# 96 slots per expert instead of 128 in a mixture-of-experts stage

## The chip, the cores and the metric

The kernel runs on one core of one Trainium2 chip, as one launch. The metric is the device time in microseconds (us) of that launch, the median of several runs. Profiles are of one execution each; their times are counted from the start of the span, the time between the first and the last instruction. Engines are named as in the profile: PE is TensorE (PEld its weight loads), DVE is VectorE, ACT is ScalarE, POOL is GpSimd, SP is SyncE, whose work here is to issue transfers.

## The reference

Two residual layers over 512 tokens of width 1024. Each has a token mixer (neighbourhood attention in layer 0, differential attention in layer 1), and then a mixture of 16 SwiGLU experts, of which each token uses two. Only the second half matters here:

```python
DEPTH, SEQ, D_MODEL = 2, 512, 1024
N_EXPERTS, TOP_K_INNER, D_EXPERT = 16, 2, 512
...
def hierarchical_moe(h, wr_g, br_g, wr_e, br_e, w_gate, w_up, w_down):
    ...
    g_p, g_idx = lax.top_k(g_prob, 1)                # one of 4 groups
    e_l, e_idx = lax.top_k(e_in, TOP_K_INNER)        # two of its 4 experts
    gate = jax.nn.softmax(e_l, axis=-1) * g_p
    expert = g_idx * EXPERTS_PER_GROUP + e_idx
    ...
    def expert_block(args):
        xb, e = args
        hid = jax.nn.silu(xb @ w_gate[e]) * (xb @ w_up[e])
        return hid @ w_down[e]
```

The results of an expert are weighted by the token's gate and added to the token's row. All inputs are float32. There are 1024 assignments of tokens to experts per layer, 64 per expert on average; how many an expert gets depends on the data.

## The kernel before

Each engine has its own instruction stream, written out by hand, and the streams meet through semaphores. Per layer the order is: projections to q, k and v, attention, output projection, router, experts, sums.

**Slots.** The router (VectorE with a few small TensorE matmuls) gives each token its two experts and its rank among the tokens of each. An expert has P = 128 slots; the token of rank r sits in slot r. From rank and expert, `hits` (512 columns of 0 and 1 per choice, L1637) and eight matmuls (L2161) make `tok_row`, the list of token rows by slot and expert. Empty slots hold a row number out of range, which the gather leaves out. A count over 128 for any expert (`fullest`, read by every engine at the end of the layer) starts a general path, which takes the tokens beyond in MORE = 3 further rounds of 128 rows for every expert.

**One expert.** GpSimd gathers the expert's rows from `h_rows` in DRAM into `xg`, [slots, 1024] (L814; L817 for the first). TensorE turns them in eight transposes (`transpose_x`, L2179) into PSUM banks 4 and 5. ScalarE copies that to `xT`, rounded to a shorter float (`xT_high`, L1209), and VectorE takes the rest, exact value less rounded one, to `xT_low` (L1646). Every product of two float32 matrices is made of three matmuls of such parts: high by high, high by low, low by high. `up` (L2195) does the gate and the up projection, each 8 x 3 matmuls with 128 tokens as the stationary operand and 512 weight columns moving. silu (ScalarE, L1181) and product (VectorE, L1651) give `hid`; four transposes turn it (`transpose_hid`, L2203), it is split in two again (L1203, L1656), and `down` (L2220) does 4 x 2 x 3 matmuls. ScalarE weights the result by the gates of the slots (`results`, L1188) and writes it to `y_rows` in DRAM (L1191), one block of 128 rows per expert.

TensorE's order in the steady state is fixed: gate(e), up(e), transpose_x(e+1), down(e-1), transpose_hid(e).

**Weights.** The weights of an expert are six units of 1 MB. SP loads them (L624) into a ring of two experts, each unit as soon as TensorE has used the one that lay there (`unit_used`). ScalarE makes the rounded part (L1160), VectorE the rest (L1548).

**End of a layer.** The results of experts 0 to 13 (`GATHERED`) come back from `y_rows`: once the write of expert 13 has landed, GpSimd issues eight indirect transfers that add rows of `y_rows` to `x` (L828), two for each of four tiles of 128 tokens. Tokens of other experts fetch a row of zeros (`ZERO_ROW`). The results of experts 14 and 15 stay on the chip and are added by matmuls with `picks` (L2300), and `last_add` (L1782) puts it all into `x`. The next layer, or the output, starts from there.

Attention uses operands with 64 partitions (L1956: 64 rows of the array) and the router some with 32 columns (L1874); these are not part of the change.

Of the kernel before, what the change touches and what calls it, by code (L numbers as in the profile page):

```python
# [16 lines left out]
P = 128  # L17
# [25 lines left out]
MORE = BLOCKS - 1  # L43
FAR_ROW = 1 << 20
GATHERED = NE - 2
ZERO_ROW = GATHERED * P
# [27 lines left out]
for _name, _w in [("ident", P), ("before", P), ("ones", P), ("iota", P), ("first_row", NE), ("falling4", 4),  # L74
                  ("falling16", 16), ("token", TT), ("mask", 512),
                  ("fold", 20)]:
    CONST[_name] = (_at, _at + _w)
    _at += _w
# [3 lines left out]
def constants():  # L82
# [11 lines left out]
    part("first_row")[:] = P * np.arange(NE)  # L94
# [85 lines left out]
def build(nc, x_in, gain_cols, ffn_g, na_qkv, na_o, na_qg, na_kg, na_rpb, df_qkv, df_o, df_qg, df_kg,  # L180
          lq1, lk1, lq2, lk2, subln_g, rel_bias, rg_w, rg_b, re_w, re_b, w_gate, w_up, w_down,
          const_in, bucket_in, out):
    with ExitStack() as ctx:
# [56 lines left out]
        xT_low_at = sb_with_twin("xT_low", [P, KD, P])  # L240
# [86 lines left out]
        xT = work[:, 1024:2048].rearrange("p (k n) -> p k n", k=KD)  # L327
# [4 lines left out]
        hidT = work[:, 3072:3584].rearrange("p (k n) -> p k n", k=KF)  # L332
        y_sb = work[:, 3584:4608]
        hidT_low = work[:, 4608:5120].rearrange("p (k n) -> p k n", k=KF)
        hits = [hits_all[:, a] for a in range(2)]
        hits_over = [rounded(first_hi[:, 1024 + 512 * a:1536 + 512 * a]).rearrange("p (t n) -> p t n", t=TT) for a in range(2)]
        picks = [rounded(first_hi[:, 512 * i:512 * i + 512]).rearrange("p (t n) -> p t n", t=TT) for i in range(2)]
# [4 lines left out]
        def xT_pair(e):  # L342

            if isinstance(e, int) and e == 1:
                return [first_hi[:, a:a + D].rearrange("p (k n) -> p k n", k=KD) for a in (0, D)]
            return xT, xT_low

        def hid_pair(e):

            if isinstance(e, int) and e == NE - 1:  # L350
                return [work[:, a:a + FE].rearrange("p (k n) -> p k n", k=KF) for a in (1024, 1536)]
# [26 lines left out]
        def y_part(i, part):  # L378

            return down_hi[:, i, part * D:(part + 1) * D]  # L380
# [32 lines left out]
        def bank(b, w=CH):  # L413
            return psum[:, b, 0:w]

# [113 lines left out]
        def _(sp):  # L529
# [64 lines left out]
            for layer in range(2):  # L594
# [58 lines left out]
                with sp.If(fullest(sp, layer) > P):  # L653
# [19 lines left out]
        def _(pool):  # L673
# [86 lines left out]
            for layer in range(2):  # L760
# [47 lines left out]
                def gather(e):  # L808
                    if not isinstance(e, int):
                        pool.wait_ge(x_turned, e * 2 + 2 * NE * layer)  # L810
                    pool.tensor_copy(tok_one[:], tok_row[:, bass.ds(e, 1)]).then_inc(pool_step, 1)  # L811
# [5 lines left out]
                pool.indirect_dma_start(xg, None, h_rows, bass.IndirectOffsetOnAxis(ap=tok_row[:, 0:1], axis=0),  # L817
# [14 lines left out]
                with pool.If(fullest(pool, layer) > P):  # L832
# [28 lines left out]
        def _(act):  # L861
# [110 lines left out]
            for layer in range(2):  # L972
# [206 lines left out]
                def silu_of(e):  # L1179
                    act.wait_ge(unit_used, nth(GATE, e) + (done + 2))  # L1180
                    act.activation(silu, bank(0), ACT.Silu).then_inc(silu_ready, 1)  # L1181

                def results(e):
# [3 lines left out]
                    for n in range(2):  # L1187
                        act.activation(y_sb[:, n * CH:(n + 1) * CH], bank(2 + n), ACT.Copy,  # L1188
# [1143 lines left out]
```

## Time and profile before

| | us |
|---|---|
| median of 3 runs | 1234.43 |
| lowest, highest | 1230.85, 1236.85 |
| the profiled execution | 1234.09 |
| its span | 1231.9 |
| of it, TensorE busy | 1154.6 (94%) |
| VectorE busy | 842.1 (68%) |
| ScalarE busy | 765.3 (62%) |
| GpSimd busy | 259.2 (21%) |

The two expert stages take about 260 us each (from 313 to 577 us and from 923 to 1187 us). The mean granted TensorE clock over the span is 0.970 of the full 2.4 GHz. A matmul's record is longer than the distance to the next one's start, since matmuls are pipelined: the pace is read from starts, or from the chain of waits, and not from the record's length.

### The profile page before, as it was taken

How to read it: one execution, taken by the hardware profiler on the slowest of the kernel's cores; microseconds unless marked ns; L12 is line 12 of the kernel's file. 1: busy time of each engine (PE TensorE's matmuls, PEld its weight loads, DVE VectorE, ACT ScalarE, POOL GpSimd, SP SyncE). 2: the span in 40 equal slices, each digit the busy share in tenths (PEclk: the TensorE clock that was granted, in tenths of full speed). 3: DMA queues.
4: the chain of work that ended last, by engine and by line, in shares of the span. 5: the costliest groups of instructions: out<-in, count | busy, mean ns of one | idle time of the engine just before them, and what ended most of it. 6: DMA issues, size and time to landing. Idle time of an engine off the chain costs nothing.

```text
span 1231.9 us, 17215 instructions
## 1 busy us (share of the span) xinstructions
PE 1154.6 (94%) x5900; PEld 927.8 (75%) x5900; DVE 842.1 (68%) x1065; ACT 765.3 (62%) x1013; POOL 259.2 (21%) x248
## 2 busy tenths in 40 slices
PE   6999999896999999999899998998969999999995
PEld 5788766585788888888788885666858888888884
DVE  3533176546799888988633325887377999888982
ACT  5534376616397887788444535786255877887771
POOL 1604465002021001100500071321021111101113
PEclk9999999897899999999999999999979999999998
DMA  9642233075699999998943230100837999999969
GB/s 296 183 152 81 85 105 90 9 272 201 211 374 395 398 394 381 396 378 315 201 156 135 93 143 16 46 30 8 329 152 276 379 385 398 395 395 376 394 230 203
DMA packets 130886, 291.23 MB, mean 236 GB/s; under 512 B 14488, under 2 KB 20776, under 8 KB 130832
## 3 DMA queue, kind: packets, MB, share of 16 engines
q1 hardware_dynamic: 113552, 253.07, 56.8%
q0 software_dynamic: 7072, 17.34, 6.1%
q10 hardware_dynamic: 10208, 20.11, 4.2%
q8 instruction: 33, 0.54, 0.2%
q14 instruction: 21, 0.17, 0.0%
HBM read 277.35 MB, written 21.52 MB: 243 GB/s over the span
## 4 chain that ended last, share of the span: by engine, by line
PE 84%; DMA 6%; DVE 4%; ACT 3%; issue 2%; POOL 1%; SPq 0%; ACTq 0%; POOLq 0%; DVEq 0%
PE psum L1852 29%; PE psum L2195 27%; PE psum L2220 12%; DMA x<-y_rows,slot_of 3%; PE psum L2179 2%; PE psum L2048 2%; PE psum L1984 2%; PE psum L1889 1%; PE psum L1956 1%; PE psum L2064 1%; PE psum L1968 1%; PE psum L2055 1%; PE psum L1824 1%; PE psum L2203 1%; DMA y_rows<-work 1%
## 5 line engine op out<-in xcount | busy, mean ns | idle before, releaser
L2195 PE MATMUL psum<-ring_rounded,work_rounded 128*128 128x512 f32 x480 | 188.3, 392 | 0.0
L1852 PE MATMUL psum<-ring_rounded,hT_rounded 128*128 128x512 f32 x448 | 171.4, 395 | 4.5 <-DVE h_rounded L1314 4.5
L1852 PE MATMUL psum<-work_rounded,hT_rounded 128*128 128x512 f32 x448 | 175.6, 392 | 0.0
L1852 PE MATMUL psum<-work_rounded,h_rounded 128*128 128x512 f32 x416 | 162.4, 390 | 0.0
L2220 PE MATMUL psum<-down_hi_rounded,work_rounded 128*128 128x512 f32 x480 | 156.0, 395 | 0.0
L1548 DVE TENSOR_TENSOR ring_rounded<-ring,down_hi_rounded 128x2048 fp32r<-128x2048 f32 x60 | 134.8, 2287 | 28.7 <-ACT down_hi_rounded L1160 28.7
L1548 DVE TENSOR_TENSOR ring_rounded<-ring,hT_rounded 128x2048 fp32r<-128x2048 f32 x64 | 143.8, 2283 | 0.0
L1548 DVE TENSOR_TENSOR ring_rounded<-ring,h_rounded 128x2048 fp32r<-128x2048 f32 x64 | 143.6, 2282 | 0.0
L1160 ACT ACTIVATE h_rounded<-ring 128x2048 fp32r<-128x2048 f32 x64 | 119.4, 1918 | 10.1 <-PE psum L2195 5.7
L1299 DVE SCALAR_TENSOR_TENSOR ring_rounded<-ring,small,work_rounded 128x512 fp32r<-128x512 f32 x88 | 61.7, 764 | 87.6 <-ACT work_rounded L903 87.6
L1160 ACT ACTIVATE hT_rounded<-ring 128x2048 fp32r<-128x2048 f32 x64 | 118.9, 1905 | 0.0
L811 POOL COPY tok_one<-tok_row 128x1 int32 x30 | 31.1, 1037 | 405.6 <-PE psum L2179 405.6
L1160 ACT ACTIVATE down_hi_rounded<-ring 128x2048 fp32r<-128x2048 f32 x60 | 111.3, 1907 | 0.0
L2195 PEld LDWEIGHTS psum<-ring_rounded,work_rounded 128*128 128x128 f32 x480 | 91.1, 190 | 18.1
L2220 PEld LDWEIGHTS psum<-down_hi_rounded,work_rounded 128*128 128x128 f32 x480 | 90.2, 188 | 17.8
L1852 PEld LDWEIGHTS psum<-ring_rounded,hT_rounded 128*128 128x128 f32 x448 | 85.2, 191 | 22.2 <-DVE h_rounded L1314 4.8
L2220 PE MATMUL psum<-ring_rounded,work_rounded 128*128 128x512 f32 x256 | 99.8, 390 | 0.0
L1852 PEld LDWEIGHTS psum<-work_rounded,hT_rounded 128*128 128x128 f32 x448 | 84.4, 188 | 19.3 <-issue 1.9
L903 ACT ACTIVATE work_rounded<-ring,small 128x512 fp32r<-128x512 f32 x88 | 56.3, 714 | 64.9 <-issue 59.8
L2195 PE MATMUL psum<-h_rounded,work_rounded 128*128 128x512 f32 x240 | 93.6, 390 | 0.0
L2195 PE MATMUL psum<-h_rounded,xT_low_rounded 128*128 128x512 f32 x240 | 93.5, 390 | 0.0
L1852 PEld LDWEIGHTS psum<-work_rounded,h_rounded 128*128 128x128 f32 x416 | 78.2, 188 | 16.3
(227 smaller groups left out, 2168.8 us busy)
## 6 DMA issues: line engine op xcount, KB each, us to landing
ring<-in_moe_w_gate SPq DMA_DIRECT2D x64, 1024.0 KB, 10.7
ring<-in_moe_w_up SPq DMA_DIRECT2D x64, 1024.0 KB, 12.4
ring<-in_moe_w_down SPq DMA_DIRECT2D x64, 1024.0 KB, 12.7
y_rows<-work ACTq DMA_DIRECT2D x28, 512.0 KB, 6.8
ring<-in_na_w_qkv SPq DMA_DIRECT2D x12, 1024.0 KB, 9.5
ring<-in_diff_w_qkv SPq DMA_DIRECT2D x12, 1024.0 KB, 7.4
ring<-in_na_w_o SPq DMA_DIRECT2D x4, 1024.0 KB, 6.2
h_rows<-h ACTq DMA_DIRECT2D x8, 512.0 KB, 4.9
```

The costliest lines, as they stand in the source:

```text
L811: pool.tensor_copy(tok_one[:], tok_row[:, bass.ds(e, 1)]).then_inc(pool_step, 1)
L903: act.activation(rounded(w_hi_of(layer, c, b)[:, at]), half_chunk(layer, s, b)[:, at], ACT.Copy, scale=gain_col[:, layer, 4 * b + k:4 * b ...
L1160: act.activation(rounded(hi_unit(kind, b, e)), raw_unit(layer, odd, kind, b), ACT.Copy).then_inc(unit_hi, 1)
L1299: dve.scalar_tensor_tensor(rounded(raw), raw, gain_col[:, layer, 4 * b + k:4 * b + k + 1], read_rounded(w_hi_of(layer, c, b)[:, at]), ALU. ...
L1548: dve.tensor_tensor(rounded(raw), raw, read_rounded(hi_unit(kind, b, e)), ALU.subtract).then_inc(unit_split, 1)
L1824: ins = pe.transpose(psum[:, to, k * P:(k + 1) * P], x[:, t, at:at + P], ident)
L1852: ins = pe.matmul(bank(b0 + t), rounded(l), rounded(r[:, k, :]), start=b == 0 and k == 0 and n == 0, stop=b == 1 and k == 3 and n == 2)
L1984: ins = pe.matmul(psum[n * HD:(n + 1) * HD, 7, tiles[0] * P:tiles[0] * P + w], na_v[:, m, k, n * HD:(n + 1) * HD], na_pT[:, n, at:at + w], ...
L2048: pe.matmul(bank((4, 2)[t % 2] + c), qk[at:at + HD, 0, t * P:(t + 1) * P], qk[at:at + HD, 1, :], start=True, stop=True).then_inc(scores_fu ...
L2179: ins = pe.transpose(psum[:, 4 + b, k * P:(k + 1) * P], xg[:, at:at + P], ident)
L2195: ins = pe.matmul(bank(to), rounded(l[:, k, :]), rounded(r), start=k == 0 and n == 0, stop=k == KD - 1 and n == 2)
L2220: ins = pe.matmul(bank(to + n), rounded(l[:, k, :]), rounded(r), start=k == 0 and m == 0, stop=k == KF - 1 and m == 2)
```

## The change

An expert has 96 slots. The tiles that have slots as rows (`xg`, `silu`, `hid`, `y_sb`, `picks`, the halves of the last two results) use 96 of the 128 partitions. The tiles of turned rows (`xT`, `xT_low`, `hidT`, `hidT_low`) and `hits` have 96 columns per block instead of 128. Blocks of `y_rows` have 96 rows. The general path starts at a count over 96 and has MORE = 4 rounds of 128 rows, on views of their old size (`xT_over`, `hidT_over`). The number of instructions outside the general path stays.

```diff
-MORE = BLOCKS - 1
+SLOTS = 96
+MORE = -(-(SEQ - SLOTS) // P)
-ZERO_ROW = GATHERED * P
+ZERO_ROW = GATHERED * SLOTS
...
-    part("first_row")[:] = P * np.arange(NE)
+    part("first_row")[:] = SLOTS * np.arange(NE)
+    part("tile_row")[:] = P * np.arange(TT)
...
-        xT_low_at = sb_with_twin("xT_low", [P, KD, P])
+        xT_low_at = sb_with_twin("xT_low", [P, KD, SLOTS])
...
+        xT_over = work[:, 1024:2048].rearrange("p (k n) -> p k n", k=KD)
+        xT = work[:, 1024:1024 + KD * SLOTS].rearrange("p (k n) -> p k n", k=KD)
+        hidT = work[:, 3072:3072 + KF * SLOTS].rearrange("p (k n) -> p k n", k=KF)
+        hits = [hits_all[:, a, :, 0:SLOTS] for a in range(2)]
...
+        def slots(b, w=CH):
+            return psum[0:SLOTS, b, 0:w]
...
-                    pool.indirect_dma_start(xg, None, h_rows, bass.IndirectOffsetOnAxis(ap=tok_one[:, 0:1], axis=0),
+                    pool.indirect_dma_start(xg[0:SLOTS], None, h_rows,
+                                            bass.IndirectOffsetOnAxis(ap=tok_one[0:SLOTS, 0:1], axis=0),
...
-                with pool.If(fullest(pool, layer) > P):
+                with pool.If(fullest(pool, layer) > SLOTS):
...
-                    act.activation(silu, bank(0), ACT.Silu).then_inc(silu_ready, 1)
+                    act.activation(silu[0:SLOTS], slots(0), ACT.Silu).then_inc(silu_ready, 1)
...
-                    act.dma_start(y_rows[bass.ds(e * P, P)], y_sb).then_inc(y_written, 16)
+                    act.dma_start(y_rows[bass.ds(e * SLOTS, SLOTS)], y_sb[0:SLOTS]).then_inc(y_written, 16)
...
-                    dve.tensor_tensor(hits[a], iota.unsqueeze(1).to_broadcast([P, TT, P]), bc(rank_of[:, a], P),
+                    dve.tensor_tensor(hits[a], iota[:, 0:SLOTS].unsqueeze(1).to_broadcast([P, TT, SLOTS]), bc(rank_of[:, a], SLOTS),
...
-                        dve.tensor_tensor(rounded(low), bank(4 + b), read_rounded(high), ALU.subtract).then_inc(xT_ready, 1)
+                        dve.tensor_tensor(rounded(low), bank(4 + b, 4 * SLOTS), read_rounded(high), ALU.subtract).then_inc(xT_ready, 1)
...
-                            ins = pe.transpose(psum[:, 4 + b, k * P:(k + 1) * P], xg[:, at:at + P], ident)
+                            ins = pe.transpose(psum[:, 4 + b, k * SLOTS:(k + 1) * SLOTS], xg[0:SLOTS, at:at + P], ident[0:SLOTS, 0:SLOTS])
...
-                            ins = pe.matmul(bank(to), rounded(l[:, k, :]), rounded(r),
+                            ins = pe.matmul(slots(to), rounded(l[:, k, :]), rounded(r),
...
-                        ins = pe.transpose(psum[:, 1, k * P:(k + 1) * P], hid[:, k * P:(k + 1) * P], ident)
+                        ins = pe.transpose(psum[:, 1, k * SLOTS:(k + 1) * SLOTS], hid[0:SLOTS, k * P:(k + 1) * P], ident[0:SLOTS, 0:SLOTS])
```

The token-list matmuls (L2161, L2169), `down`, the splits and the copies are changed in the same way.

## Rows read from the trace of the kernel before

**Rows 1.** Busy us of PE, PEld, DVE, ACT, POOL; granted clock, DMA share, GB/s.
```profile
323.00:576.00 253.00, 253.00 (x1203) 210.73 (x1202) 227.25 (x155) 203.05 (x171) 30.37 (x28) 1.00 1.02 380
```

**Rows 2.** The chain of waits through one expert: start, length, engine and line.
```profile
446.39 0.87 PE psum L2179 x8
447.27 5.46 PE psum L2220 x24
452.73 0.44 PE psum L2203 x4
453.17 10.92 PE psum L2195 x48
```

**Rows 3.** Transfers of gate weights, 330 to 365 and 540 to 575 us: median to landing.
```profile
ring<-in_moe_w_gate SPq DMA_DIRECT2D x4, 1024.0 KB, 8.7
...
ring<-in_moe_w_gate SPq DMA_DIRECT2D x2, 1024.0 KB, 17.3
```

**Rows 4.** Timeline of SP and ScalarE: the issue of a gate unit, its next use.
```profile
456.11 0.37 SPq L624 DMA_DIRECT2D ring<-in_moe_w_gate  x1
...
476.51 1.90 ACT L1160 ACTIVATE hT_rounded<-ring 128x2048 fp32r<-128x2048 f32 x1
```

**Rows 5.** The chain of waits from token list to first matmul, layer 0.
```profile
304.42 1.89 PE psum L2161 x8
...
307.48 5.11 DMA work<-h_rows,tok_row
...
312.72 1.10 PE psum L2179 x4
...
313.85 0.60 ACT work_rounded L1209
...
314.48 0.70 DVE xT_low_rounded L1646
```

**Rows 6.** The chain of waits behind the experts: the write of expert 13, both layers.
```profile
578.17 4.80 DMA y_rows<-work
...
1188.91 6.50 DMA y_rows<-work
```

**Rows 7.** GpSimd's DMA queue from 955 to 970 us: packets, MB, share.
```profile
q0 software_dynamic: 144, 0.34, 5.8%
```

**Rows 8.** Weight loads by shape: rows * columns of the stationary operand, busy, mean ns.
```profile
L2195 PEld LDWEIGHTS psum<-h_rounded,work_rounded 128*128 128x128 f32 x240 | 45.1, 188 | 9.3
...
L2203 PEld LDWEIGHTS psum<-cst,work 128*128 128x128 f32 x128 | 16.0, 141 | 4.2
...
L1874 PEld LDWEIGHTS psum<-hT,wr 128*32 128x32 f32 x128 | 3.0, 109 | 1.1 <-issue 0.7 <-DVE x L1582 0.3
```

**Rows 9.** Busy time by stage as in rows 1, at the first expert's start.
```profile
312.00:318.00 6.00, 4.72 (x15) 3.77 (x16) 3.84 (x4) 1.19 (x2) 1.22 (x2) 0.50 0.03 7
```

**Rows 10.** Timeline of TensorE in that stretch; these matmuls are five apart.
```profile
315.81 0.63 PE L2195 MATMUL psum<-ring_rounded,work_rounded 128*128 128x512 f32 x1
...
317.95 0.63 PE L2195 MATMUL psum<-first_hi_rounded,work_rounded 128*128 128x512 f32 x1
```

**Rows 11.** Timeline of the weight loads of the first transposes.
```profile
312.69 0.18 PEld L2179 LDWEIGHTS psum<-cst,work 128*128 128x128 f32 x1 [1.08 <-issue]
...
312.75 0.22 PEld L2179 LDWEIGHTS psum<-cst,work 128*128 128x128 f32 x1
...
312.96 0.23 PEld L2179 LDWEIGHTS psum<-cst,work 128*128 128x128 f32 x1
```

**Rows 12.** Groups of instructions by shape: count, busy us, mean ns, idle before.
```profile
L1548 DVE TENSOR_TENSOR ring_rounded<-ring,hT_rounded 128x2048 fp32r<-128x2048 f32 x64 | 143.8, 2283 | 0.0
...
L1160 ACT ACTIVATE hT_rounded<-ring 128x2048 fp32r<-128x2048 f32 x64 | 118.9, 1905 | 0.0
```

**Rows 13.** Timeline of TensorE in attention: a 128-row matmul, then 64-row ones.
```profile
143.62 0.39 PE L1852 MATMUL psum<-work_rounded,h_rounded 128*128 128x512 f32 x1
143.93 0.70 PE L1956 MATMUL psum<-qkT 64*128 64x256 f32 x4
```

More of the change, by code:

```diff
@@ L73 @@
 _at = 0
-for _name, _w in [("ident", P), ("before", P), ("ones", P), ("iota", P), ("first_row", NE), ("falling4", 4),
+for _name, _w in [("ident", P), ("before", P), ("ones", P), ("iota", P), ("first_row", NE), ("tile_row", TT), ("falling4", 4),
                   ("falling16", 16), ("token", TT), ("mask", 512),
@@ L350, in hid_pair @@
             if isinstance(e, int) and e == NE - 1:
-                return [work[:, a:a + FE].rearrange("p (k n) -> p k n", k=KF) for a in (1024, 1536)]
+                return [work[:, a:a + KF * SLOTS].rearrange("p (k n) -> p k n", k=KF) for a in (1024, 1536)]
             return hidT, hidT_low
@@ L378, in y_part @@
         def y_part(i, part):
[L380 removed]
+            return down_hi[0:SLOTS, i, part * D:(part + 1) * D]
         def hi_unit(kind, b, e):
@@ L652, in _ @@
                     load(1, 0, qkv_use(1, 0, 0), cols(qkv_w[1], 0), KD)
-                with sp.If(fullest(sp, layer) > P):
+                with sp.If(fullest(sp, layer) > SLOTS):
                     sp.wait_ge(unit_used, UNITS * (layer + 1))
@@ L1245, in _ @@
                 y_high(1, 6)
-                with act.If(fullest(act, layer) > P):
+                with act.If(fullest(act, layer) > SLOTS):
                     act.wait_ge(y_written, 16 * GATHERED * (layer + 1) + 16)
@@ L1650, in hidden @@
                     dve.wait_ge(unit_used, nth(UP, e) + (done + 2))
-                    dve.tensor_tensor(hid, silu, bank(6), ALU.mult).then_inc(hid_ready, 1)
+                    dve.tensor_tensor(hid[0:SLOTS], silu[0:SLOTS], slots(6), ALU.mult).then_inc(hid_ready, 1)
                 def hidT_lower(e):
@@ L1735, in _ @@
                 y_low(1, 6)
-                with dve.If(fullest(dve, layer) > P):
+                with dve.If(fullest(dve, layer) > SLOTS):
                     further = mo[layer]
@@ L2160, in _ @@
                     for t in range(TT):
-                        ins = pe.matmul(bank(6, NE), hits[a][:, t, :], tok_hot[a][:, t, :],
+                        ins = pe.matmul(slots(6, NE), hits[a][:, t, :], tok_hot[a][:, t, :],
                                         start=a == 0 and t == 0, stop=a == 1 and t == TT - 1)
@@ L2168, in _ @@
                     for t in range(TT):
-                        ins = pe.matmul(bank(7, NE), hits[a][:, t, :].bitcast(F32), gate_hot[a][:, t, :],
+                        ins = pe.matmul(slots(7, NE), hits[a][:, t, :].bitcast(F32), gate_hot[a][:, t, :],
                                         start=a == 0 and t == 0, stop=a == 1 and t == TT - 1)
@@ L2254, in _ @@
                 down(NE - 1, 1, first=True, to=6)
-                with pe.If(fullest(pe, layer) > P):
+                with pe.If(fullest(pe, layer) > SLOTS):
                     further = mo[layer]
@@ L2278, in _ @@
                                 for k in range(KD):
-                                    ins = pe.matmul(bank(n), xT[:, k, :], w_over_of[layer][:, n, k * CH:(k + 1) * CH],
+                                    ins = pe.matmul(bank(n), xT_over[:, k, :], w_over_of[layer][:, n, k * CH:(k + 1) * CH],
                                                     start=k == 0, stop=k == KD - 1)
@@ L2289, in _ @@
                                     at = k * D + n * CH
-                                    ins = pe.matmul(bank(7 if n else 3), hidT[:, k, :], w_over_of[layer][:, 2, at:at + CH],
+                                    ins = pe.matmul(bank(7 if n else 3), hidT_over[:, k, :], w_over_of[layer][:, 2, at:at + CH],
                                                     start=k == 0, stop=k == KF - 1)
```

61 lines of the change are left out of this document (30 added, 31 removed).

## The prediction

> **What bounds the kernel now.** I read the profile from the whole to one expert. The question is whether the expert stages wait for TensorE, for VectorE and ScalarE, or for the weights, because the change touches a little of all of them. The busy time by stage says that TensorE has no idle time between 323 and 576 us, at full granted clock, while the DMA engines are as full [rows 1]. A full DMA does not yet mean that anyone waits for it. The chain of waits decides that: through one expert it runs on TensorE alone, 0.87 us for eight transposes of x, 5.46 us for 24 matmuls of the down projection, 0.44 us for four transposes of the hidden tile, 10.92 us for 48 matmuls of gate and up, 17.69 us in all [rows 2]. A matmul starts every 10.92/48 = 0.2275 us, a transpose every 0.109 us. So a change pays inside an expert only if it changes these two paces.
>
> The weights are the next limit. A gate unit takes 8.7 us from issue to landing early in the stage and 17.3 us at its end [rows 3]: the transfers fall behind by about 0.7 us per expert. The gate unit issued at 456.11 us is for the use that ScalarE begins at 476.51 us, one expert pair on [rows 4], 20.4 us later, so some 3 us are left at the end of the stage.
>
> Ahead of each expert stage a serial chain sets the time [rows 5], and behind it another: the write of the last gathered expert's results, then eight additions from y_rows, one waiting on the other [rows 6]. In both TensorE stands or runs at half clock.
>
> **Whether the change does what it says.** Everything rests on no expert having more than 96 tokens, or else the general path runs. The reference evaluated on its own inputs gives 44 to 79 tokens per expert in layer 0 and 43 to 84 in layer 1. The trace agrees: the gather of layer 1's expert 3, the one with 84, moves 0.34 MB [rows 7], which is 84 rows of 4 KB. So the general path stays out, and its edits (four rounds, the _over views, the new factor) cost nothing: the same comparison skips them as now.
>
> **The matmuls (gate, up, down).** Their stationary operand goes from 128 to 96 columns; what moves, 512 columns, stays, and so does their number. A weight load takes 188 ns for 128 columns and 109 ns for 32 [rows 8], that is 0.82 ns per column, so 96 columns save 26 ns. It lies under the running matmul. Is part of it exposed? At a granted clock of 0.50 (1.2 GHz) [rows 9] matmuls start (317.95-315.81)/5 = 0.428 us apart [rows 10]; at full clock (2.4 GHz) half of that, 0.2140, would be the pace of the columns, and 0.2275 is seen. If the 13.5 ns of excess came from the load, a quarter of it would go, 3.4 ns. But at half clock the load is as long beside its matmul and no excess shows, so I take 0. On the path lie, per layer, 720 matmuls of gate and up (experts 0 to 14) and 336 of down (0 to 13), 2112 in all: bounds 0 and 7.1 us of gain.
>
> **The transposes** are the largest term. Their stationary operand keeps 128 columns but has 96 rows, and the identity that moves through has 96 columns instead of 128. If the moving columns set the pace, 0.109 us becomes 0.082. If the load sets it, nothing changes. No row here has a transpose of another width, so the question goes to the nearest one. A transpose's load takes 141 ns where a matmul's with as many columns takes 188 [rows 8]: it is the shorter load, by half of the 105 ns that the columns cost, so some 50 ns. At half clock the loads start 0.21 us apart [rows 11], about twice the 0.109, while the first load of that group makes way for the second after 0.06 us (312.69 to 312.75). A load of that length cannot be what takes 0.21 us; the moving columns remain. I take 27 ns each. On the path lie, per layer, 8 transposes of x for experts 1 to 15 and 4 of the hidden tile for experts 0 to 13: 176, in both layers 352, so 9.6 us. Bounds: 0 and 9.6.
>
> The Trainium skill speaks against this term: "TensorE: Matmul & The Clock Gate", section "LDWEIGHTS (loading the stationary operand)", has the load's time go by its columns, not its rows, at columns over 1.2 in ns. By that rule the transposes' load stays at an estimated 107 ns, which is within 2 ns of their pace of 109, and the term is 0. The 0.82 ns per column above agrees with the rule for matmuls; the shorter load of transposes does not. That case is the second rival below.
>
> **The chain ahead of the experts** [rows 5], once per layer, the same steps in both. VectorE costs (2283-700)/1536 = 1.03 ns per element beyond its fixed part and ScalarE (1905-600)/1536 = 0.85 ns [rows 5, 12]; 128 elements fewer give 0.13 us in each of two hits and one xT_low, and 0.11 us in one ScalarE copy: 0.50 us. The eight matmuls that list the tokens move only 16 columns, take 1.89/8 = 0.236 us each, so the load paces them: a quarter off, 0.47 us (bounds 0 and 0.47). The first four transposes of x run at half clock, 0.21 us apart: 0.21 us (0 or 0.21). The first gather (5.11 us) lists 96 rows instead of 128, but moves the same 63; I take 0.1 us, bounds 0 and a quarter of it, 1.3. Sum 1.28, twice: 2.6 us, bounds 1.0 and 5.0.
>
> **The tail** [rows 6]. The write of expert 13 is 384 KB instead of 512 KB. It took 4.80 and 6.50 us among weight loads. A quarter off both is 2.8 us; the bytes alone, 0.13 MB at 380 GB/s [rows 1], are 0.34 us each, 0.7 in all. I take the middle, 1.7 us. The additions from y_rows fetch as many rows as before: 0.
>
> The Trainium skill names 128 partitions and at least 1 MiB per DMA for full bandwidth ("DMA: Bandwidth & Descriptors", section "Rules for kernel authors"). By that a write of 96 partitions would lose rate as it loses bytes, the tail would give 0 and the sum 1.7 us less; no row here has a write of 96 partitions.
>
> **What is hidden.** The other 26 writes, the gathers, and the ScalarE and VectorE work of an expert lie under TensorE's 17.69 us: 0 while that cover lasts. silu, hid and the results work on 96 partitions with as many elements each, so they don't shorten. The shorter tiles help the cover rather than wear it. A write fewer by 0.13 MB is 0.34 us of DMA per expert at 380 GB/s, and TensorE gets faster by 12 x 0.027 = 0.33 us per expert, so the weights should fall behind about as fast as now.
>
> **Sum.** 9.6 + 2.6 + 1.7 = 13.9 us off the profiled execution's 1234.09 us: 1220. That execution is 0.3 us below the median of the three runs, 1234.43, which lie 6 us apart, so I make no correction.
>
> **Rivals.**
> *The transposes don't shorten*, because their 128-column load paces them. For it: 0.109 us is close to what a matmul's load costs for 128 columns (105 ns by rows 8). Against: the short load in rows 11. Gain left: 2.2 + 1.7, so 1230.
> *The matmuls shorten too*: a quarter of the 13.5 ns goes, 1220 - 7 = 1213. For it: the excess is there and unexplained. Against: the half clock.
> *The weights become the bound*: if a write of 96 rows keeps the DMA busy as long as one of 128, the transfers lose a further 0.33 us per expert, 4.6 us over 14 experts, against 3 us in hand; TensorE then waits up to 2 us per layer: 1224. For it: landing times that double. Against: the queue that has fewer bytes to move.
> *Slower: a cost at each change of shape.* TensorE would go between 96-row transposes and 128-row matmuls with 96 columns, 15 groups of x and 14 of hid per layer, two edges each, 116 edges on the path. The nearest row is the change from 128-row matmuls to 64-row ones: 143.62 to 143.93 us, 0.31 instead of 0.2275 [rows 13], 0.08 us. At that price 9.6 us are given back, 1230; at the whole latency behind a matmul's pace (0.39-0.2275 = 0.16 us) 18.9 us, and the kernel ends at 1239. It decides from 13.9/116 = 0.12 us per edge. Against: 96 needs the same 128-wide array that 128 does, where 64 does not.
> *The general path runs*, from 97 tokens in one expert: 64 rounds of 24 matmuls and 12 transposes, at least 6.8 us each, so 430 us more per layer. Against: the counts.
>
> **How the numbers follow.** About 0.5% (6 us) is what a measurement of this kernel can tell from no change: faster is below 1228.3, slower above 1240.6. Chances: the forecast 0.46 (1214 to 1226), transposes unchanged 0.22, matmuls shorter too 0.14, weights bound 0.07, edges 0.07, general path 0.01, something unnamed 0.03. Faster: 0.45 of the forecast, a third of the second (the term of the tail and the chain at their upper bounds), all of the third and most of the fourth, 0.72. Slower: 0.03 of the edges, 0.01 and 0.03 of the rest, 0.07. The remaining 0.21 is the same. The range of 8 in 10 runs from the third case with its own spread to the second with its own: 1210 to 1233.
>
> **What would show it.** Transposes with 96 columns at 0.082 us (eight in 0.66, four in 0.33) and 17.36 us per expert; matmuls still at 0.2275; weight loads of about 162 ns; landing times no longer than 18 us at the stage's end; the token-list matmuls at 1.4 us; the y_rows write of expert 13 at 4 to 5.5 us. The forecast is wrong if the transposes keep 0.109, if the first matmul behind a transpose starts later than now, or if TensorE shows waits for ring_rounded.

## The result and the profile after

| | before | after |
|---|---|---|
| median, us (20 runs each, same chip) | 1236.33 | 1231.3 |
| lowest to highest | 1230.85 to 1238.88 | 1227.22 to 1235.7 |
| the profiled execution, its span | 1234.09, 1231.9 | 1230.14, 1228.0 |

The ratio is 0.9959, with a 95% interval of 0.9950 to 0.9969. The change makes the kernel faster by 5 us; 14 were forecast. That is clear of the noise, but less than the 6 us (0.5%) from which the prediction speaks of faster.

Lines have moved by about ten: `transpose_x` is now L2189, `transpose_hid` L2213, `up` L2205, `down` L2230. This is the chain of waits of the changed kernel through one expert; it answers to [rows 2].

```profile
445.87 0.66 PE psum L2189 x8
446.53 5.55 PE psum L2230 x24
452.08 0.33 PE psum L2213 x4
452.41 11.12 PE psum L2205 x48
```

The twelve transposes went from 1.31 to 0.99 us, exactly the 0.082 us each of the forecast. But the 24 matmuls of down went from 5.46 to 5.55 us and the 48 of gate and up from 10.92 to 11.12. Together 17.66 us, where 17.69 stood and 17.36 was forecast. What the transposes gave, the matmuls took back: 11.12/48 = 0.2317 us instead of 0.2275. From the end of the first projection to the write of expert 13 the expert stage of layer 0 takes 255.12 us instead of 255.67.

It is not that TensorE waits for something: it has no idle time between 323 and 576 us, as before [rows 1]. Nor is a load longer; these are the weight loads of the changed kernel (count, busy us, mean ns, idle before), to be held against [rows 8].

```profile
L2230 PEld LDWEIGHTS psum<-down_hi_rounded,work_rounded 128*96 128x96 f32 x480 | 77.4, 161 | 31.5
...
L2213 PEld LDWEIGHTS psum<-cst,work 96*128 96x128 f32 x128 | 14.3, 140 | 5.1
```

A matmul's load takes 161 ns, 27 less than with 128 columns, as forecast, and yet each matmul starts 4 ns later behind the one before it.

The chain of waits ahead of the experts in layer 0, for [rows 5], with `hits` ahead of it and the first gate projection behind it:

```profile
303.89 0.94 DVE hits L1647 x2
...
304.88 1.46 PE psum L2171 x8
...
307.53 4.04 DMA work<-h_rows,tok_row
...
311.71 0.89 PE psum L2189 x4
...
312.62 0.50 ACT work_rounded L1219
...
313.14 0.57 DVE xT_low_rounded L1656
...
313.75 8.45 PE psum L2205 x24
```

The rows of the kernel before that answer to the first and the last one:

```profile
303.16 1.21 DVE hits L1637 x2
...
315.22 7.28 PE psum L2195 x24
```

Every step of the chain is shorter, the gather by 1.07 us. From the first of the `hits` to the first matmul it takes 9.86 us instead of 12.06. Yet the first projection takes 1.17 us more: the granted clock of TensorE goes from 0.50 to 1.00 at about 319.6 us, before the change at about 318.5, so that 13 matmuls instead of 7 start at the slow pace. In six further profiles of kernels with 96 slots this projection takes 8.25 to 8.48 us, so it is not one odd execution. From the first of the `hits` to the end of the projection it is 18.31 us instead of 19.34: of 2.2 us, 1.0 arrive. (The projections end at 322.20 and 322.50 us, only 0.3 apart, because the chain began 0.73 us later in the profile after, for work ahead of it that the change doesn't touch.) Layer 1, where the chain takes 10.05 instead of 11.26 us, keeps its 1.2 us: to the end of the projection 17.37 instead of 18.74.

The two writes of expert 13 in the chain of waits behind the experts, for [rows 6]:

```profile
577.32 4.77 DMA y_rows<-work
...
1186.24 5.29 DMA y_rows<-work
```

They give 0.03 and 1.21 us. In nine further profiles with writes of 96 rows the same two took 4.50 to 6.51 and 5.24 to 6.68 us, so one pair of profiles does not size this term. Gate units land 16.7 us after their issue between 540 and 575 us, where [rows 3] had 17.3.

### The profile page after: what moved, and what is told of

Read it like the earlier page. It is cut to its first block, busy times and chain, and to the rows that moved or that the text cites. A ratio compares the mean times of both kernels' runs of the same rounds, so it can differ in the third digit from the quotient of the medians.

```text
span 1228.0 us, 17215 instructions
## 1 busy us (share of the span) xinstructions
PE 1152.3 (94%) x5900; PEld 857.0 (70%) x5900; DVE 829.0 (68%) x1065; ACT 755.0 (61%) x1013; POOL 281.4 (23%) x248
## 4 chain that ended last, share of the span: by engine, by line
PE 84%; DMA 5%; DVE 4%; ACT 3%; issue 3%; POOL 1%; SPq 0%; ACTq 0%; POOLq 0%; DVEq 0%
PE psum L1862 29%; PE psum L2205 28%; PE psum L2230 13%; DMA x<-y_rows,slot_of 3%; PE psum L2058 2%; PE psum L2189 2%; PE psum L1994 2%; PE psum L1899 1%; PE psum L1966 1%; PE psum L2074 1%; PE psum L1978 1%; PE psum L2065 1%; PE psum L1834 1%; POOL x L838 1%; DMA y_rows<-work 1%
## 5 line engine op out<-in xcount | busy, mean ns | idle before, releaser
L2205 PE MATMUL psum<-ring_rounded,work_rounded 128*96 128x512 f32 x480 | 190.2, 396 | 0.0
L2230 PE MATMUL psum<-down_hi_rounded,work_rounded 128*96 128x512 f32 x480 | 156.9, 397 | 0.0
L819 POOL COPY tok_one<-tok_row 96x1 int32 x30 | 30.0, 1002 | 381.6 <-PE psum L2189 381.6
L2205 PEld LDWEIGHTS psum<-ring_rounded,work_rounded 128*96 128x96 f32 x480 | 78.6, 164 | 32.7
L2230 PE MATMUL psum<-ring_rounded,work_rounded 128*96 128x512 f32 x256 | 100.2, 392 | 0.0
L2230 PEld LDWEIGHTS psum<-down_hi_rounded,work_rounded 128*96 128x96 f32 x480 | 77.4, 161 | 31.5
L2205 PE MATMUL psum<-h_rounded,xT_low_rounded 128*96 128x512 f32 x240 | 94.7, 395 | 0.0
L2205 PE MATMUL psum<-h_rounded,work_rounded 128*96 128x512 f32 x240 | 94.4, 394 | 0.0
```

Of the source, the lines that this page charges most:

```text
L819: pool.tensor_copy(tok_one[0:SLOTS], tok_row[0:SLOTS, bass.ds(e, 1)]).then_inc(pool_step, 1)
L2205: ins = pe.matmul(slots(to), rounded(l[:, k, :]), rounded(r), start=k == 0 and n == 0, stop=k == KD - 1 and n == 2)
L2230: ins = pe.matmul(slots(to + n), rounded(l[:, k, :]), rounded(r), start=k == 0 and m == 0, stop=k == KF - 1 and m == 2)
```

## The experiments

Times are medians; ratios are against the kernel before, run on the same chip, with 95% intervals. Four kernels first take the pace apart. "Blocks" are the turned 128-row tiles of `xT`, `xT_low`, `hidT`, `hidT_low`, from which the matmuls load their stationary operand; in the change they lie packed, 96 columns (384 bytes) apart.

**Blocks 128 columns apart.** All else as in the change; VectorE and ScalarE write the tiles with a gap behind each block.

```diff
-        xT = work[:, 1024:1024 + KD * SLOTS].rearrange("p (k n) -> p k n", k=KD)
+        xT = work[:, 1024:2048].rearrange("p (k n) -> p k n", k=KD)
...
-                            ins = pe.matmul(slots(to), rounded(l[:, k, :]), rounded(r),
+                            ins = pe.matmul(psum[0:LOADED, to, :], rounded(l[:, k, 0:LOADED]), rounded(r),
```

> The changed kernel, but the blocks of turned rows and of turned hidden tiles lie 128 columns apart again, with 96 of them written and loaded. Only the address of each stationary block differs from the changed kernel. Theory A (the matmul's pace hangs on how many stationary columns are loaded, 0.2315 us at 96 against 0.2275 at 128): the pace stays at 0.2315 and the time within 2 us of the changed kernel's, about 1231. Theory B (blocks of 384 bytes are read worse than blocks of 512 bytes): the pace goes back to 0.2275, and with 2112 matmuls on the path the time falls by 2112 x 0.004 = 8.4 us to about 1223. Theory C (it is neither, for example what else the core's memory does in that stage): 0.2315.

Measured: 1230.57 us, 0.9953 (0.9934 to 0.9971). Through one expert:

```profile
448.60 0.66 PE psum L2190 x8
449.26 5.53 PE psum L2231 x24
454.79 0.33 PE psum L2214 x4
455.12 11.04 PE psum L2206 x48
```

Gate and up run at a pace of 0.2300 us: the distance gives back 1.7 of the 4 ns.

**128 columns loaded.** As the one above with `LOADED = P`: the matmuls load a whole block, of which 32 columns are zeros or old values that no one reads.

> As the kernel with blocks 128 columns apart, and the matmuls of gate, up and down load all 128 columns and write 128 rows of the result; the last 32 columns hold old values, and their result rows are never read. Transposes still have 96 columns, results and transfers 96 rows. Theory A: the pace goes back to 0.2275, the transposes stay at 0.082, the time is about 1223. Theory B: the same if addresses matter, so this run tells A from C, and the run before tells A from B. Theory C: the pace stays at 0.2315 and the time at 1231.

Measured: 1228.51 us, 0.9945 (0.9922 to 0.9968).

```profile
460.58 0.66 PE psum L2191 x8
461.24 5.52 PE psum L2232 x24
466.76 0.33 PE psum L2215 x4
467.10 10.96 PE psum L2207 x48
```

From 17.66 to 17.47 us. Loading more columns makes gate and up faster by another 2 ns per matmul in the mean (11.04 to 10.96). Down stays at a mean of 0.2300, but this mean hides two paces, as its weight loads show:

```profile
461.11 0.19 PEld L2232 LDWEIGHTS psum<-ring_rounded,work_rounded 128*128 128x128 f32 x1
...
463.19 0.19 PEld L2232 LDWEIGHTS psum<-ring_rounded,work_rounded 128*128 128x128 f32 x1
...
466.14 0.19 PEld L2232 LDWEIGHTS psum<-down_hi_rounded,work_rounded 128*128 128x128 f32 x1
```

These are the loads of the second, the eleventh and the last of the 24 matmuls. The first nine steps take 2.08/9 = 0.2311 us each, the other thirteen 2.95/13 = 0.2269, which is the pace that the kernel before settles at; there the steps are at 0.227 from the fourth on in down and from the seventh in gate and up. Gate and up do the same here, from the eleventh on. So with 128 columns loaded from blocks of 512 bytes the settled pace is back, and what is left of the loss sits in the ten matmuls behind the transposes. The matmuls of the change are slow to the end.

**Transposes of 128 columns again**, blocks 128 apart and 96 columns loaded.

```diff
-                            ins = pe.transpose(psum[:, 4 + b, k * SLOTS:(k + 1) * SLOTS], xg[0:SLOTS, at:at + P], ident[0:SLOTS, 0:SLOTS])
+                            ins = pe.transpose(psum[:, 4 + b, k * P:(k + 1) * P], xg[:, at:at + P], ident)
```

> As the kernel with blocks 128 columns apart (matmuls load 96 columns), but the transposes have 128 rows and 128 columns again, of which 96 are copied on. If the transposes' gain is what carries the change, their pace goes back to 0.109 us, 352 of them on the path cost 352 x 0.027 = 9.5 us more, and the time is about 1241 (under theory B about 1232). If the transposes were hidden, the time stays at 1231.

Measured: 1236.57 us, 1.0003 (0.9988 to 1.0017).

```profile
447.53 0.87 PE psum L2190 x8
...
454.37 11.04 PE psum L2206 x48
```

Six us slower than with 96 columns: the gain of the transposes is on the path, and without it the change is worth nothing. The chain says 28 x 0.32 = 9.0 us; the intervals of the two ratios allow some 3 to 9.

**112 slots, packed.** `SLOTS = 112` in the changed kernel, blocks 448 bytes apart.

> The changed kernel with 112 slots. Transposes at 0.109 x 112/128 = 0.095 us under the moving-column theory. The matmuls' pace: theory A, with the excess over 0.214 going in a line from 13.5 ns at 128 columns to 17.5 at 96, 0.2295 us; theory B, 448-byte blocks, 0.2315; theory C, 0.2315. Time: gain of the transposes 352 x 0.0136 = 4.8 us, loss 2112 x 0.002 = 4.2 us under A, so about 1234; under B and C 1237.

Measured: 1237.17 us, 1.0009 (0.9992 to 1.0026). Transposes 0.77 and 0.39 us, down 5.56, gate and up 11.12: a pace of 0.2317, that of 96 packed columns. With the transposes of 128 and 96 columns this gives 0.109, 0.096 and 0.082 us, a straight line through the moving columns. The number of loaded columns alone does not set the matmuls' pace.

**Groups of matmuls where nothing else runs.** Between the last down projection and the sums of layer 1, where no weights move:

```diff
+                    st, mv = rounded(raw_unit(1, 1, UP, 0)), rounded(raw_unit(1, 1, DOWN, 0))
+                    for j in range(48):
+                        pe.matmul(psum[0:96, 0, :], st[:, 0 + 128 * (j % 7):0 + 128 * (j % 7) + 96], mv[:, CH * (j % 4):CH * (j % 4) + CH], start=j == 0, stop=j == 47)
...
```

> The changed kernel with 15 groups of 48 matmuls of 512 moving columns added between the last expert's down projection and the additions of layer 1, where no weights are being loaded any more. They write one PSUM bank, nobody reads it, and the output does not change. Each group has its own number of stationary columns and its own distance between the blocks of them: 128 columns 128 apart first and last, and 96 packed, 96 and 112 at a distance of 128, 112 packed, 128 columns at 144 and 160, some at a shifted start, 96 at 112 and 256, 120, 64. The kernel gets longer by about 15 x 11 = 165 us. Theory one (the number of columns sets the pace): 0.2275 us at 128, about 0.2288 at 112, 0.2300 at 96, whatever the distance. Theory two (the distance sets it): every group whose blocks are not 512 bytes apart, 128 columns at 144 and 160 among them, runs at about 0.2317, the others at 0.2275 to 0.2300. Theory three (other engines and transfers that use the same memory at the same time cost the 2 to 4 ns): here all groups run at one pace, at or below 0.2275.

The timeline of TensorE (start, length, line, shape); a group's pace is the distance to the next group's start over 48:

```profile
1231.10 11.20 PE L2273 MATMUL psum<-ring_rounded 128*96 128x512 f32 x48
1242.14 11.26 PE L2275 MATMUL psum<-ring_rounded 128*112 128x512 f32 x48
1253.24 11.15 PE L2277 MATMUL psum<-ring_rounded 128*112 128x512 f32 x48
1264.22 11.36 PE L2279 MATMUL psum<-ring_rounded 128*128 128x512 f32 x48
1275.43 11.31 PE L2281 MATMUL psum<-ring_rounded 128*128 128x512 f32 x48
...
1364.30 11.07 PE L2297 MATMUL psum<-ring_rounded 128*128 128x512 f32 x48
1375.21 7.44 PE L2343 MATMUL psum<-down_hi_rounded,first_hi_rounded 96*128 96x512 f32 x32
```

The last group (128 columns, blocks 128 apart) takes 10.91/48 = 0.2273 us, the first shown (96, blocks 128 apart) 0.2300, 112 packed 0.2313, 112 in blocks 128 apart 0.2288, 128 columns at distances of 144 and 160 columns 0.2335 and 0.2323. The other groups: 96 packed 0.2323, 120 columns 0.2333, 64 columns 0.2302, 128 from column 16 on 0.2331 and from 32 on 0.2325, 96 from 16 on 0.2285, 96 at distances of 112 and 256 columns 0.2313 and 0.2302. These are close to the paces of the expert stage (0.2275, 0.2300, 0.2317), while from 1240 us on the DMA engines, VectorE and ScalarE are idle: the differences don't need contention with them. And neither columns nor distance alone orders them.

**112 columns loaded**, blocks 128 apart (`LOADED = 112`).

> The changed kernel with the blocks of turned rows 128 columns apart and 112 columns of each loaded (96 of tokens, 16 of zeros or old values that no one reads). It lies between 96 loaded (48 matmuls in 11.04 us, a matmul every 0.2300) and 128 loaded (10.96 us, 0.2276). If each column fewer costs its share, 0.2288 and 11.0 us. If anything below 128 columns costs the same step, 0.2300 and 11.04 us. Transposes as with 96 slots: eight in 0.66 us, four in 0.33.

Down 5.52, gate and up 11.02 us, 17.53 through one expert; 1226.81 us in a single run. Gate and up lie between the two, as a share for each column would have it.

**88 slots, 128 columns loaded**, and the change itself beside it.

> As the kernel that keeps 128 loaded columns (blocks 128 apart), but with 88 slots per expert; the fullest expert has 84. The transposes move 88 columns: at 0.82/96 us per column 0.075 us each, eight in 0.60 us, four in 0.30. That is 352 x 7 ns = 2.4 us less than with 96 slots and 128 columns loaded, which took 1228.5: 1226, or 0.992 of the kernel before. The matmuls stay at 0.2276 to 0.2286. Rival: the first matmul behind the transposes has to wait for its load of 128 columns, 0.107 us, so that shorter transposes only lengthen that wait: then 1228.5 stays.

> The changed kernel as it is, on the same chip and beside the same runs of the kernel before as the one with 88 slots, to compare the two: 1231, 0.996 of the kernel before. If the one with 88 slots and 128 loaded columns is better than the change, it stands 4 to 5 us below this one.

With 88 slots 1255.55 us, 1.0154 (1.0130 to 1.0179); the change 1231.78, 0.9958 (0.9941 to 0.9975). The transposes did take 0.61 and 0.30 us. But gate units land after 15.6 us in the median, where 96 slots with 128 loaded columns had 12.3, and the chain of waits runs over the queue of SP: the weights had become the bound, by nothing but eight rows fewer.

**The place of the loaded columns.** Groups as above, blocks 128 apart throughout, columns from another start.

> As the first kernel with added groups of matmuls, but the blocks lie 128 columns apart throughout and only the place of the loaded columns inside a block changes: 96 columns from column 0, 8, 16, 24, 32, 40, 48, 64 and 96 on, 112 from 16, 104 from 0 and 24, 128 from 0, 64 and 96, 64 from 64, 88 from 32 and 40. In the first such kernel 128 from 0 took 0.2273 us, 96 from 0 0.2300, 96 from 16 0.2285, 112 from 0 0.2288, 120 from 0 0.2333, 128 from 16 0.2331, 128 from 32 0.2325. Theory one (the end of the loaded columns counts): 96 from 32, 112 from 16 and 64 from 64 end where 128 from 0 ends and take 0.2273 like it; a group that ends off a multiple of 16 columns (96 from 8, 24 and 40, 104) takes about 0.233. Theory two (only a whole block of 128 columns from its start is fast): all groups of fewer columns lie at 0.2285 to 0.233, and 128 from 64 and from 96 at about 0.233. The kernel gets longer by some 18 x 11 = 198 us; its output does not change.

The timeline of the weight loads; a group's length is that of 47 paces and one load:

```profile
1207.99 10.85 PEld L2269 LDWEIGHTS psum<-ring_rounded 128*128 128x128 f32 x48
1218.88 10.97 PEld L2271 LDWEIGHTS psum<-ring_rounded 128*96 128x96 f32 x48
...
1251.87 11.13 PEld L2277 LDWEIGHTS psum<-ring_rounded 128*96 128x96 f32 x48
1263.07 11.05 PEld L2279 LDWEIGHTS psum<-ring_rounded 128*96 128x96 f32 x48
...
1384.96 10.99 PEld L2301 LDWEIGHTS psum<-ring_rounded 128*88 128x88 f32 x48
1396.02 10.81 PEld L2303 LDWEIGHTS psum<-ring_rounded 128*88 128x88 f32 x48
```

From the starts: 128 columns from 0 take 0.2269 us, 96 from 0 0.2300, from 24 (L2277) 0.2333, from 32 (L2279) 0.2317, 88 from 32 (L2301) 0.2304, and 88 from 40 (L2303) (10.81-0.15)/47 = 0.2268. 128 columns from 64, half a block off, take 0.2269; the other eleven groups lie between 0.2285 and 0.2335. Both theories fell: 96 from 32 ends at a block's end and is slow, 88 from 40 and 128 from 64 are not a whole block from its start and are fast.

**128 and 112 loaded columns, more rounds; and a gather of 88 rows.** The third kernel has 96 slots and 128 loaded columns and changes only the gathers:

```diff
-                    pool.indirect_dma_start(xg[0:SLOTS], None, h_rows,
-                                            bass.IndirectOffsetOnAxis(ap=tok_one[0:SLOTS, 0:1], axis=0),
+                    pool.indirect_dma_start(xg[0:88], None, h_rows,
+                                            bass.IndirectOffsetOnAxis(ap=tok_one[0:88, 0:1], axis=0),
```

> The kernel with 96 slots, blocks 128 columns apart and 128 columns loaded once more, with more rounds and beside the one that loads 112. It took 1228.5 us, 0.9945 of the kernel before (0.9922 to 0.9968); the change takes 0.996 (0.9941 to 0.9975). If the matmuls' pace is what the change lost, 0.994 to 0.995 comes out again, an interval that lies below 0.996.

> As the one beside it, with 112 columns loaded. Through one expert its one look showed 0.66 + 5.52 + 0.33 + 11.02 = 17.53 us, where 128 loaded columns give 17.47 and the change 17.66. By that chain it is 28 x 0.06 = 1.7 us slower than with 128 and 3.6 us faster than the change: 1228 to 1230, 0.9945 to 0.996. The single time of that look, 1226.8, is within the spread of a single run.

> The kernel with 96 slots and 128 loaded columns, and only the gather of an expert's rows lists 88 rows instead of 96 (the fullest expert has 84, so the same rows are fetched); write, transposes and matmuls stay at 96. It asks why 88 slots throughout took 1255.6 us: there a gate unit landed after 15.6 us in the median instead of 12.3, a gather after 9.8 instead of 7.2, and TensorE stood still for the weights. Theory one: the gather's 88 rows spread unevenly over the DMA engines and hold up the weights; then the gathers take 9 to 10 us again, the weights move at 355 GB/s instead of 381 between 400 and 540 us, and the kernel takes about 1250. Theory two: the write of 88 rows does it, and this kernel stays at 1228.

128 loaded: 1230.57 us, 0.9937 (0.9917 to 0.9956). 112 loaded: 1229.78 us, 0.9930 (0.9909 to 0.9951). Both are faster than the kernel before, and by their ratios 2 to 4 us faster than the change, but the intervals still touch. In the first profile with 128 loaded the expert stage takes 252.36 us where the change takes 255.12; but the write of expert 13 then takes 6.51 and 6.65 us, and 5.93 and 6.68 in the second, where the change has 4.77 and 5.29. The gather of 88 rows, in a single run: 1250.1 us. GpSimd's queue in that kernel (packets, MB, share), and its busy times from 400 to 540 us, of which the last column is GB/s:

```profile
q0 software_dynamic: 7072, 17.34, 6.9%
```

```profile
400.00:540.00 140.00, 137.51 (x661) 113.31 (x660) 117.01 (x76) 106.29 (x91) 22.61 (x16) 1.00 1.04 362
```

The first of these rows in the kernel that gathers 96 rows, and in the kernel before, which lists 128:

```profile
q0 software_dynamic: 6048, 17.34, 6.5%
```

```profile
q0 software_dynamic: 7072, 17.34, 6.1%
```

The same bytes in more packets than with 96 rows; a gather lands after 10.2 us instead of 7.2, and the core moves 362 GB/s instead of 381. The number of packets by itself is not the reason: with 128 listed rows it is the same, and there a gather lands after 7.0 us. So it is the gather that costs some 20 of the 27 us which 88 slots lost against 96 with as many loaded columns; the write of 88 rows was not tried by itself.

**88 turned rows, from column 40 or from 32.** Lists, gathers and writes stay at 96 rows; rows 88 to 95 of a slot, which no expert uses here, are not computed. The two kernels differ in one number.

```diff
+TURN, AT = 88, 40
...
-                            ins = pe.matmul(slots(to), rounded(l[:, k, :]), rounded(r),
+                            ins = pe.matmul(psum[0:TURN, to, :], rounded(l[:, k, AT:AT + TURN]), rounded(r),
```

> The changed kernel with lists, gathers and writes of 96 rows as they are, but only 88 rows turned (no expert has more than 84 here; rows 88 to 95 of a slot are not computed), blocks 128 columns apart, and the 88 turned rows in columns 40 to 127 of a block, where the added groups ran at 0.2268 us. If the place of the loaded columns sets the pace: 48 matmuls in 10.89 us, 24 in 5.44, eight transposes in 0.60 and four in 0.30, 17.23 us through one expert against 17.66 of the change; 28 experts on the path give 12 us less, 1219 to 1222, what was forecast for the change. Rival: the weights, which landed ever later before, become the bound; then TensorE shows waits and the time stays at 1225 or above. If the pace in the kernel follows something else than in the added groups, it is at 0.230 or above as with 96 columns, and the time is 1227.

> The same, with the 88 turned rows in columns 32 to 119 of a block: nothing differs but eight columns of place. The added groups ran at 0.2306 there. If the place sets the pace: 48 matmuls in 11.07 us, 24 in 5.53, 17.50 us through one expert, 28 x 0.27 = 7.6 us above the kernel with column 40, 1227 to 1229. If the place means nothing inside the kernel, both take the same time.

Column 40: 1230.85 us, 0.9954 (0.9937 to 0.9971). Column 32: 1230.14 us, 0.9955 (0.9940 to 0.9970). No difference; place alone fell as a theory for the expert stage. The chain of waits with column 40, layer 0, from the second projection on:

```profile
325.45 10.89 PE psum L2206 x48
336.34 0.30 PE psum L2214 x4
336.65 5.56 PE psum L2206 x24
...
348.69 11.12 PE psum L2206 x48
```

The first 48 matmuls run at 0.2269 us, as the added group did, and behind the next transposes the same instruction runs at 0.2317, and keeps it. In layer 1 the first 48 are slow already, with the same eight transposes ahead of them:

```profile
934.14 11.12 PE psum L2206 x48
```

With column 32 every third expert's 48 matmuls take 11.08 us and those of the two between 11.20. TensorE shows no waits for weights in the expert stages of either.

**What stands ahead of a group.** Equal groups of matmuls behind four transposes of 64, 88, 96 or 128 columns, or none.

```diff
+                    for k in range(4):
+                        pe.transpose(psum[:, 1, k * 96:(k + 1) * 96], hid[0:96, k * P:(k + 1) * P], ident[0:96, 0:96])
+                    for j in range(48):
+                        pe.matmul(psum[0:88, 0, :], st[:, 40 + 128 * (j % 7):40 + 128 * (j % 7) + 88], mv[:, CH * (j % 4):CH * (j % 4) + CH], start=j == 0, stop=j == 47)
...
```

> Groups of 48 matmuls added at the end as before, where nothing else runs, but ahead of most groups stand four transposes that move 64, 88, 96 or 128 columns. Matmuls with 88 columns from 40: without transposes twice, then behind 88, 96, 128, 64; 88 from 32 behind 88 twice and behind 128; 96 from 0 without, behind 96, behind 128; 128 from 0 without, behind 96, behind 128; at last 88 from 40 without. Theory one (what ran before sets the pace): 88 from 40 takes 0.2268 us without transposes and 0.2317 behind 88 columns, as in the expert stage, and 96 and 128 columns may change by a step too. Theory two (the load and its place alone): each kind of group keeps its pace whatever stands ahead, 0.2268, 0.2306, 0.2300 and 0.2270, and what moved the pace in the expert stage is something else, such as the operands' places there. The output does not change; the kernel gets longer by some 175 us.

The weight loads; all groups shown have 88 columns from 40:

```profile
1217.35 0.53 PEld L2271 LDWEIGHTS psum<-cst,work 88*128 88x128 f32 x4
1217.81 10.89 PEld L2273 LDWEIGHTS psum<-ring_rounded 128*88 128x88 f32 x48
1228.78 11.04 PEld L2275 LDWEIGHTS psum<-ring_rounded 128*88 128x88 f32 x48
1239.90 0.54 PEld L2277 LDWEIGHTS psum<-cst,work 96*128 96x128 f32 x4
1240.38 10.68 PEld L2279 LDWEIGHTS psum<-ring_rounded 128*88 128x88 f32 x48
...
1376.11 10.81 PEld L2321 LDWEIGHTS psum<-ring_rounded 128*88 128x88 f32 x48
```

Without transposes ahead, the same 48 matmuls take 11.04 us in one place (L2275, behind a slow group) and 10.81 in another (L2321, behind a group that loads 128 columns). Behind transposes the first load comes early, so the length is not the pace. By the starts of the single matmuls, from the eighth on, they follow each other every 0.2317 us behind four transposes of 88 columns (L2273) and every 0.2266 behind four of 96 (L2279): 5 ns per matmul with nothing but the width of those transposes changed. Behind 128 and 64 columns it is 0.2317 again. The other kinds of groups hardly move, whatever stands ahead: 96 from 0 at 0.2300, 128 from 0 at 0.2267 to 0.2270, 88 from 32 at 0.2307. So one kind of group has two paces, and what ran before goes with which; theory one holds for it, theory two for the others. Each order ran once here. That it is not chance is likely, as two profiles of the change (the second is that of the run beside the 88 slots) have the same steps, matmul by matmul, to 0.1 ns in the mean.

## Why the prediction was wrong

**The step that failed** is "so I take 0" for the matmuls, with bounds of "0 and 7.1 us of gain". They cost 4.2 ns each in gate and up and 3.75 in down: 1440 x 4.2 + 672 x 3.75 ns = 8.6 us of loss. 13.9 less 8.6 is 5.3; the medians say 5.0. That the two agree so well is in part luck, as the terms of the chain and the tail were off as well: the two profiles give 1.0 us in the two expert stages, 2.4 in the chains with the first projections and 1.2 in the writes, 4.7 in all, while their spans differ by 3.9; the rest lies in stretches that the change doesn't touch. The prediction asked whether the 13.5 ns beside the columns' own 0.2140 came from the load, thought only of a shorter load that helps, and left out that where and how many columns are loaded could move those 13.5 ns up. That these do move them the experiments show: settled, 0.2269 us with 128 columns from blocks of 512 bytes, 0.2300 with 96 from the same places, 0.2317 with 96 packed. The rival "the matmuls shorten too" fell in the same place, with the sign the other way.

**The transposes** were right in mechanism and size: 0.082 us, and 0.096 with 112 columns. The rival that their load sets the pace fell with it: the load still takes 140 ns, and a transpose starts every 82. By the Trainium skill ("TensorE: Matmul & The Clock Gate", section "LDWEIGHTS (loading the stationary operand)") a load of 128 columns would take an estimated 107 ns whatever its rows. That the rows don't count agrees with the trace (141 ns recorded with 128 rows, 140 with 96); that such a load would hold a transpose to 107 ns does not, as transposes start 82 ns apart. For matmuls the rule agrees: 32 columns fewer, 27 ns less.

**Slower by a cost at each edge** was the rival nearest to what happened, a loss inside TensorE that eats the transposes' gain, but its place was wrong: the first matmul behind the transposes starts no later (the second load comes 0.08 to 0.09 us after the first, before 0.11), and the loss lies on all matmuls of the change. With 128 loaded columns, where the settled pace is back, the loss that remains does lie behind the transposes.

**The chain ahead of the experts** was sized at 1.28 us per layer and gave 2.2 and 1.2. The gather, taken at 0.1, gave 1.07 and 0.10. What the prediction did not see is that in layer 0 a chain that ends sooner meets a clock that rises no sooner (at 319.6 us, before at 318.5): 1.0 us of the 2.2 was left behind the first projection. For the stretch behind the experts its remark that TensorE stands or runs at half clock does not hold in layer 0: before the change TensorE is busy there until 600 us, at a granted clock of 1.00. No term hangs on that.

**The tail** gave 1.24 us in the two writes of this pair of profiles; 1.7 was the middle of two bounds. The additions behind the write of layer 0, put at 0, took 28.5 us instead of 27.4, which no experiment explains. The Trainium skill names 128 partitions and 1 MiB for full bandwidth ("DMA: Bandwidth & Descriptors", section "Rules for kernel authors"). What 96 partitions cost in rate these runs leave open: at 577 us the write of 384 KB takes as long as that of 512 did, at 1186 us it is shorter by 19%, and the median of the 28 writes goes from 6.8 to 6.4 us.

**The weights** stayed hidden, and the general path out, as forecast. With 88 rows listed the weights did become the bound, by a gather that takes longer where the rival had named the write.

**Left open.** Which rule inside TensorE ties the pace to the loaded columns' number, place and history is not shown, so a pace can't be told ahead for a new shape. In these kernels a matmul with fewer loaded columns also writes fewer rows of its result; the two were not tried apart. The kernels with 128 or 112 loaded columns come nearest to the forecast, 0.993 to 0.9945; why with 128 the matmuls behind the transposes need ten steps to reach their pace, where the kernel before needs three to six, is open too.

## What to carry to other kernels

A smaller stationary operand is not a cheaper matmul: where the load lies under the running matmul, what can move is the pace, and here it moved up. When a cost is set to nothing because it is hidden, bound it on the side of loss as well, and try the new operand shape in a few dozen matmuls by themselves, behind the instructions that will stand ahead of them. Change the number of rows of a gather with its landing time in view.

## What the runs showed of the hardware

- Matmuls of 512 moving columns, each with a load of its own, ran here at paces of 0.2268 to 0.2335 us at a granted clock of 1.00, with nothing else running. Most values come close to a few steps, some 1.6 ns apart (0.2269, 0.2285, 0.2300, 0.2317, 0.2333). 128 stationary columns in blocks of 512 bytes have the fast one; shifted by 64 bytes they take 0.2331, by 256 bytes 0.2269 again.
- One and the same group, 88 columns from column 40, ran at 0.2268 or 0.2317 within one kernel; what differs is what TensorE did before it.
- Transposes go by the columns that move, 0.109, 0.096 and 0.082 us for 128, 112 and 96, while their loads stay at 140 ns.
- A gather that lists 88 rows instead of 96 and fetches the same ones needs 10.2 us instead of 7.2 to land, and the core's traffic falls from 381 to 362 GB/s; the kernel took 20 us longer, in one run. The Trainium skill has a rule that fits ("DMA: Bandwidth & Descriptors", section "Why a DMA increments its semaphore by 16 and not by 1"): a transfer is split over the largest number of engines, up to 16, that divides its slowest dimension on both sides, which makes, as an estimate, 16 for 96 rows, 16 for 128 and 11 for 88. The landing times go with it (7.2, 7.0 and 10.2 us); that only 11 were at work, no run here shows.
